# The first half of head pair 0 by tiles, with dilation 16 at its end, in a hybrid decoder layer

**Trace summary.** The page is one execution under the profiler, slowest core; times in us unless marked ns, Lnnn a source line. Parts: engine busy times, 40 slices in busy tenths (PEclk is TensorE's granted clock), DMA queues, the critical chain, the costliest instruction groups (busy, mean ns, idle before and its releaser), DMA issues.

```text
span 1201.0 us, 23698 instructions; the slowest of 8 cores (1182.1 to 1201.0 us)
## 1 busy us (share of the span) xinstructions
PE 905.9 (75%) x8378; PEld 490.1 (41%) x8484; DVE 742.4 (62%) x1314; ACT 526.0 (44%) x809; POOL 50.2 (4%) x77
## 2 busy tenths in 40 slices
PE   2745881996888967889697786787978787768775
PEld 1322350654446543465444543333333343333332
DVE  2424761666667755777445565667675768695786
ACT  0102331563554634546454453554544443444553
POOL 2000010010010100010000000000000000000000
PEclk9886986997899988899898798999999898999897
DMA  9982117157655476443520304314332334332423
GB/s 151 177 165 64 32 29 133 50 102 149 136 81 106 99 137 127 83 96 93 114 67 15 76 28 97 102 53 112 106 110 91 81 112 138 101 113 77 130 91 140
DMA packets 126787, 119.04 MB, mean 99 GB/s; under 512 B 53664, under 2 KB 108208, under 8 KB 124752
## 3 DMA queue, kind: packets, MB, share of 16 engines
q1 hardware_dynamic: 96192, 92.06, 26.9%
q0 software_dynamic: 30480, 25.47, 15.6%
HBM read 108.01 MB, written 34.95 MB: 119 GB/s over the span
## 4 chain that ended last, share of the span: by engine, by line
PE 41%; DVE 19%; DMA 15%; issue 13%; ACT 8%; SPq 2%; DVEq 1%; ACTq 0%; POOL 0%; POOLq 0%
PE ps_u L750 19%; DMA pkva<-arena 5%; PE ps_u L757 5%; PE ps_o L818 4%; PE scores L781 4%; PE ps_u L762 4%; DMA t_rot<-arena 3%; PE ps_d L830 3%; DVE arena L1226 3%; DMA t_v<-arena 2%; ACT arena L957 2%; DMA arena<-t_rot 2%; ACT arena L915 2%; DVE arena L1192 2%; DVE arena L1016 2%
## 5 line engine op out<-in xcount | busy, mean ns | idle before, releaser
L750 PE MATMUL ps_u<-xT_sb,arena 128*128 128x512 bf16 x1508 | 392.8, 409 | 105.9 <-DVE arena L1016 59.8
L915 ACT ACTIVATE arena<-scores 128x1024 bf16<-128x1024 f32 (+1 forms) x236 | 239.5, 1017 | 158.4 <-PE scores L781 156.9
L750 PEld LDWEIGHTS ps_u<-xT_sb,arena 128*128 128x128 bf16 x1600 | 152.4, 103 | 294.1 <-issue 161.2
L1192 DVE TENSOR_TENSOR arena<-arena 128x1024 bf16<-128x1024 bf16 (+1 forms) x236 | 161.1, 683 | 138.5 <-ACT arena L915 137.5
L818 PE MATMUL ps_o<-arena 128*64 128x128 bf16 (+1 forms) x1616 | 103.8, 246 | 70.5 <-DVE arena L1202 38.0
L757 PE MATMUL ps_u<-arena 128*128 128x512 bf16 x498 | 121.8, 389 | 33.6 <-ACT arena L891 13.1
L781 PE MATMUL scores<-arena 64*128 64x128 bf16 (+1 forms) x1616 | 111.9, 256 | 46.5 <-DMA arena<-t_rot 40.1
L762 PE MATMUL ps_u<-arena,xT_sb 128*128 128x128 bf16 x1856 | 126.6, 232 | 13.0 <-DVE arena L1016 11.3
L762 PEld LDWEIGHTS ps_u<-arena,xT_sb 128*128 128x128 bf16 x1856 | 117.0, 105 | 25.8 <-issue 24.3
L818 PEld LDWEIGHTS ps_o<-arena 128*64 128x64 bf16 x1616 | 57.1, 115 | 148.8 <-issue 145.5
L781 PEld LDWEIGHTS scores<-arena 64*128 64x128 bf16 x1616 | 58.7, 115 | 99.5 <-issue 98.6
(11 more groups left out here) (119 smaller groups left out, 794.0 us busy)
## 6 DMA issues: line engine op xcount, KB each, us to landing
arena<-ca SPq DMA_DIRECT2D x48, 256.0 KB, 5.0
arena<-x SPq DMA_DIRECT2D x21, 512.0 KB, 5.1
y<-arena SPq DMA_DIRECT2D x21, 512.0 KB, 3.3
xT_sb<-xT POOLq DMA_DIRECT2D x8, 1024.0 KB, 44.5
arena<-t_v SPq DMA_DIRECT2D x16, 512.0 KB, 5.2
pkva<-arena SPq DMA_DIRECT2D x32, 256.0 KB, 3.3
arena<-ca POOLq DMA_DIRECT2D x48, 128.0 KB, 5.6
xT_sb<-x SPq DMA_DIRECT2D x11, 512.0 KB, 5.0
```

What stands on the lines that cost most here:

```text
L750: mm = e.matmul(bank[:, :], lhsT=w[:, kc, c:c + 128], rhs=xT[:, T, kc, :], start=(kc == 0), stop=(kc == 7))
L915: e.activation(out=pT[i % 2][:, :, lo:], in_=scores[i % 2][:, :, lo:], func=AF.Exp, scale=0.125).then_inc(m_ex.sem, 1)
L1192: e.tensor_tensor(out=p, in0=p, in1=m, op=ALU.mult).then_inc(m_mk.sem, 1)
```

**Old kernel.**

| | us |
|---|---|
| median of three runs | 1203.75 |
| the profiled execution | 1202.66 |
| its span, core 4, the slowest | 1201.0 |
| spans of the eight cores | 1182.1 to 1201.0 |
| TensorE matmuls busy | 905.9 (75%) |
| VectorE busy | 742.4 (62%) |
| ScalarE busy | 526.0 (44%) |
| mean granted TensorE clock, core 4 | 0.898 |

**Computes.**

```python
h = einsum('bsd,de->bse', x, w_in)                  # D_MODEL 1024, one projection
qa, ka, va, ga, qb, kb, vb, gb = split(h)           # mixer A: 8 heads of 64; mixer B: 8 query, 2 KV heads
qa, ka, qb, kb = rope(...)                          # the first 16 of 64 dims of each head
for d in (1, 4, 16):                                # mixer A: three strided patterns
    m, den, o = band_partial(dilate(qa, d), dilate(ka, d), dilate(va, d))   # distances 0..128 in the dilated row
oa = merge(the three, weighted by their denominators)
ob = merge(band_partial(qb, kb, vb), sink)          # window 128, learned sink
mix = concat(oa * silu(ga), ob * silu(gb))
y = layer_norm(ALPHA * x + mix @ w_o)
```

**Modification.** Half (0, 0) is planned anew. The lead has tiles 0 and 1 only, 10 units, in the order RK, V, RQ, K, Q. The steps of tiles 0 to 3 come first, as sets of kind "acc" that end with a copy of both banks into accO and accD. The four residues of dilation 16 come last, as sets of kind "F16" that end with the two adds and the gate; their gate unit projects the tokens of one residue of all four tiles, and their mix writes the same tokens. The units of tiles 2 to 7 are spread over the steps, and so are the four KO units of pair 0, which stood in the first eight steps of half (0, 1) before. Each of the first four tiles has its own stores, row loads and V1 load, and its own semaphores. POOL holds back the inputs of tiles 4 to 7 until RK of tiles 1 to 4 has run, and pair 1's weights until RK of tile 5. The sample's first q, v and k loads move by some steps.

```diff
+    lead = tile(0) + tile(1)          # tile(T): RK, V, RQ, K, Q
+    for T in range(4):
+        add_set(_tile_groups(T, 1) + _tile_groups(T, 4), kind="acc", j=0, H=0, T=T)
+    for r in range(4):
+        add_set(_d16_groups(0, r), kind="F16", j=0, H=0, r=r, T=r)
+        gates.append((len(steps) - 1, ("G", 0, r, 1)))
+    spread(tile(2), 0, 3)
+    spread(tile(3), 3, 7)
+    spread(tile(4), 7, 11)
...
+    spread([("K", 0, 6, 0), ("Q", 0, 6, 0), ("K", 0, 7, 0), ("Q", 0, 7, 0)], 16, 18)
+    spread([("KO", 0, 4 + t, 0) for t in range(4)], 17, 19)
-                if j == 0:
-                    spread([(k, 0, T, 0) for T in range(4, 8) for k in ("RK", "RQ", "V", "K", "Q")], base, base + n - 3)
...
-                spread([u for t in range(4) for u in (("Q", j + 1, t, 0), ("KO", j, 4 + t, 0))], base, base + n16)
+                spread([u for t in range(4) for u in (("Q", j + 1, t, 0), ("KO", j, 4 + t, 0)) if j or u[0] == "Q"], base, base + n16)
...
+                rhs = xT[:, 0:4, kc, T * 128:(T + 1) * 128] if (kind, x) == ("G", 1) else xT[:, T, kc, :]
...
+        elif st["kind"] == "F16":
...
+            for o, bank, acc, name in ((uo, bankO, accO, "uo"), (md, bankD, accD, "ud")):
+                e.tensor_tensor(out=o[:, :].rearrange("p (t m q) -> p t m q", t=4, q=4), in0=bank[:, :].rearrange("p (q t m) -> p t m q", q=4, t=4),
+                                in1=acc.rearrange("p (t r x) -> p r t x", t=4, r=4)[:, r].rearrange("p t (m q) -> p t m q", q=4),
+                                op=ALU.add).then_inc(m_f.sem, 1)
...
         for t in range(8):
+            if t >= 4:
+                e.wait_ge(m_un.sem, m_un.at[("RK", 0, t - 3, 0)])
             e.dma_start(out=xT[:, t], in_=d_xT[t].rearrange("p (k f) -> p k f", k=8)).then_inc(m_xT[t].sem, 16)
...
+        e.wait_ge(m_un.sem, m_un.at[("RK", 0, 5, 0)])
         e.dma_start(out=wA[1], in_=d_wA[1].rearrange("p (k f) -> p k f", k=8)).then_inc(m_wA[1].sem, 16)
...
+        elif kind == "Q" and j == 0 and T < 4:
+            tsl = slice(T * 512, (T + 1) * 512)
+            for b in range(2):
+                e.wait_ge(m_rst[b].sem, m_rst[b].at[("RK" if rbuf[("RK", 0, T, 0)] == b else "RQ", 0, T, 0)])
+            e.wait_ge(m_ea.sem, m_ea.at[u])
+            for n, out in ((0, QT), (1, KT)):
+                for h in range(2):
+                    src = t_rot[n].rearrange("(x h f) t -> h x f t", x=2, h=8)[h][:, :, tsl]
+                    e.dma_start(out=out[64 * h:64 * h + 16, tsl], in_=src).then_inc(m_rows0[T].sem, 16)
+            e.wait_ge(m_vst.sem, m_vst.at[(0, 0, T)])
+            e.dma_start(out=V1[:, 4 * T:4 * T + 4, :], in_=t_v[tsl, :].rearrange("(b p) c -> p b c", p=128)).then_inc(m_v0[T].sem, 16)
```

More of the change, by code:

```diff
@@ L177, in _plan @@
         fill.setdefault(len(steps) + 2 + n // 2, []).append(("O", 0, 7, n))
-    item = [start[(0, 1)] + 3 + n * 104 // 48 for n in range(48)]
+    item = [start[(0, 1)] + 4 + n * 103 // 48 for n in range(48)]
     for j, at in enumerate((start[(0, 0)] + 8, start[(0, 1)] + 17, start[(1, 0)] + 17, start[(2, 0)] + 5)):
@@ L424, in build @@
     m_rkb = tally("b_k_rope_rows_in", 32)
+    m_rows0 = [tally("first_rows_in%d" % t, 64) for t in range(4)]
+    m_v0 = [tally("first_v1_in%d" % t, 16) for t in range(4)]
     m_vst = tally("v_rows_out", 16)
@@ L453, in setkey, with held, gated @@
         return (st["kind"], st["j"], st["r"] if st["kind"] == "d16" else st["T"], st["H"])
-    SETS = [setkey(st) for st in STEPS if st["last"] and st["kind"] != "d16"]
+    def held(st):
+        return st["kind"] in ("d16", "acc")
+    def gated(u):
+        return ("F16", 0, u[2], 0) if u[3] else ("A" if u[0] == "G" else "B", u[1], u[2], u[2] // 4)
+    SETS = [setkey(st) for st in STEPS if st["last"] and not held(st)]
     fnum = {k: n for n, k in enumerate(SETS)}
@@ L558, in build @@
         st = ended(i - 1)
-        if st and st["kind"] != "d16":
+        if st and not held(st):
             m_mix.add(setkey(st))
@@ L571, in build @@
             k = setkey(st)
[L572 removed]
+            if held(st):
                 m_ao.add(k)
                 m_f.add((k, "acc"))
[L575 removed]
+            elif st["kind"] in ("A", "F16"):
                 for o in ("uo", "ud", "u", "m"):
@@ L581, in build @@
                     m_f.add((k, o))
-            if st["kind"] != "d16":
+            if not held(st):
                 m_lr.add((k, 0))
@@ L772, in pe_scores @@
                 e.wait_ge(m_rkb.sem, m_rkb.at[st["T"]])
-        elif ("rows", st["j"], st["H"]) not in seen:
+        elif st["kind"] == "acc":
+            if ("rows", "acc", st["T"]) not in seen:
+                seen.add(("rows", "acc", st["T"]))
+                e.wait_ge(m_rows0[st["T"]].sem, 64)
+        elif st["kind"] != "F16" and ("rows", st["j"], st["H"]) not in seen:
             seen.add(("rows", st["j"], st["H"]))
@@ L789, in pe_pv @@
                 e.wait_ge(m_v1b.sem, m_v1b.at[st["T"]])
+        elif st["kind"] == "acc":
+            if ("v", "acc", st["T"]) not in seen:
+                seen.add(("v", "acc", st["T"]))
+                e.wait_ge(m_v0[st["T"]].sem, 16)
         else:
@@ L794, in pe_pv @@
                 e.wait_ge(m_v16.sem, m_v16.at[key])
-                e.wait_ge(m_v1.sem, m_v1.at[key])
+                if key != (0, 0):
+                    e.wait_ge(m_v1.sem, m_v1.at[key])
         if st["first"] and i:
@@ L904, in act_unit @@
         else:
-            k = ("A" if kind == "G" else "B", j, T, T // 4)
+            k = gated(u)
             if fnum[k]:
```

89 lines of the change are left out of this document (63 added, 26 removed).

**After the run.** Run time went down by 3.2%.

The changed kernel took 1169.53 us as the median of three runs (1161.17 to 1171.8) beside 1203.04 for the kernel before: ratio 0.968, 95% interval 0.963 to 0.974. The quotient of the two medians alone is 0.972, inside that interval. Repeated later on another chip the changed kernel took 1163.80 beside 1204.42, ratio 0.964 (0.959 to 0.970). Forecast were 1162 us, range 1144 to 1186. In some executions the cores of one die run at a lower granted clock and the whole takes some per cent longer (1213.49 us in one here), and every median and ratio of this document leaves those out.

The account below looks back on a forecast made before the run. Two TensorE holes, 15.50 and 22.20 us, were taken as the bound, with scores waiting for rotary rows from DRAM. 1202.7 - 41.6 (earlier step 18) - 4 + 1 + 3 = 1161.1, plus 1.1: 1162 us, range 1144 to 1186.

Parts of the forecast that it names:

- First scores: Start of attention, after tile 0's rows return from DRAM: at 56 us (50 to 66) where it was 100.2.
- First scores to step 18: First scores to step 18's values: 90 us work plus 6, 8, 6 and 5, 115 in all, ending at 171.
- Steps 11 to 15: Eleven units, six rotary: VectorE needs about 35 us, TensorE 27, so 8 us added; VectorE over 80% busy.
- Rows of tiles 1 to 3: Rotary rows after tile 0: nearly covered by the steps; 5 us for late rows, including the half's end.
- rival 1: Rows stay slow and the old pace stays: first scores at 62, 1174 us, or 1184; chance 0.14.
- The hole at 186.7: TensorE's wait at the half's end: 22.2 us become 3 to 5, with V7's store far from the cache loads.
- Rival 2: Hole at the half's end stays open by 15 of 22.2 us, for K7 and Q7 rows: 1174 us; chance 0.08.
- KO units: Four units moved ahead of the next half: 1.83 us each in the work there, 4 us saved behind.
- The clock: The 33 us behind the old hole: clock falls from 0.95 to 0.87 without a pause ahead, 3 us lost.
- The rest of the program: Step 18's values to the end: 4 us less than 988; growth by more than 5 us makes the forecast wrong.
- Rival 3: Gates on bulk loads make inputs late; xT5 to xT7 each holding TensorE 5 us gives 1177 us; chance 0.05.
- Rival 4: SP's serial store and load chain costs 40 us a tile, slower than before: 1230 us; chance 0.05.

Follow-up runs that it names:

- experiment 7: Changed kernel with two KO units later, xT6 let in after Q of tile 3 and wA1 after RK of tile 7: 1177.65 us, ratio 0.970.
- Experiment 5: Kernel before, second group of the sample's V cache loads moved later, three loads instead of six beside the V store: 1204.13 us beside 1211.01, ratio 0.994.
- experiment 4: Changed kernel with four KO units back in the next half: 1164.13 us, ratio 0.965; middle way, two at steps 20 and 22: 1165.07, ratio 0.961.
- Experiment 6: Changed kernel with twelve 2 KB transfers, one behind the other, before the next half's first scores: 1187.54 us, ratio 0.984.
- experiment 1: Changed kernel without POOL's two waits, so all bulk loads are queued at once: 1183.34 us, ratio 0.980.

**Why the prediction was right, and where it was not.**

**First scores.** Forecast 56 with a TensorE wait of about 9 us; measured 54.64 and 7.65. The store took 12.16 us where 10 was taken (and 9 to 12 foreseen for tile 0), the landing 6.27 where 7.1 to 8.2 was taken. Four row loads were issued in 2.71 us, as worked out (2.5). By the rule of the Trainium skill, "DMA: Bandwidth & Descriptors", section "Rules for kernel authors", the small loads had to cost by the prediction's estimate 5 us more at the first tile; here they did not, since the last of the four, issued at 48.2, landed 6.27 us later, faster than either 64 KB landing of before. The 2 us of that estimate are what the Trainium skill, same page, section "Anatomy of one DMA", states for transfers that POOL issues, and these are SP's. The 64 KB loads had other traffic beside them, so no run here compares the sizes alone.

**First scores to step 18.** Forecast 115 us, measured 118.93. Its parts: work 90 plus 6 for low clock, against 98.56 us busy; idle 8 + 6 + 5 = 19, against 20.4. The clock term was mis-sized a little: not one fall but four, after each wait. The unit at 55.50 took 3.38 us in place of 1.90, that at 85.38 3.60, two at 165.48 6.43 in place of 3.73 (the granted clock was at its lower level, 1.2 GHz, for a part of each); with what stands around them and behind the wait at 122.80 some 8 us in place of 6. The granted clock of the ten us from 50 and from 80 (columns as in rows 1):

```profile
50.00:60.00 10.00, 5.36 (x41) 2.99 (x42) 2.09 (x4) 1.73 (x2) 0.53 (x1) 0.66 0.50 128
80.00:90.00 10.00, 5.44 (x41) 2.06 (x36) 2.26 (x5) 2.01 (x3) 0.00 (x0) 0.66 0.39 100
```

Steps 11 to 15 took 36.5 us (forecast 35), but **the reason given for them missed**. VectorE was to be over 80% busy and to bound them; it was busy 26.82 of 36.50 us, 73%. The largest wait there is 4.63 us, at 122.80: ScalarE could not overwrite the V output buffer for V6 until V5's store, 8.05 us long, had landed (the wait of 6.0 us above), so VectorE's cast and the sample's unit came late. The prediction did not look at the output stores. That store left at 112.93, while wA1, let in at 108.46, was landing, and it was quicker when that gate was moved (experiment 7). TensorE was idle 7.1 us in steps 11 to 15, where 8 were counted for VectorE: this term came out by luck. From step 15's values to step 18's 5.5 us are idle, forecast 6, but 2.0 of them are the wait for the next half's rows, which the forecast counted elsewhere.

**Rows of tiles 1 to 3.** "Nearly covered", 5 us: measured 4.56 at tile 2 plus 1.99 at the half's end, 6.6. Tile 2's wait comes from xT6, whose gate opens just as these rows leave: with that gate moved it is gone on all cores (experiment 7). It is what rival 1 described, at one tile in place of all. Tile 1's and tile 3's rows cost nothing on this core; on cores 1 and 3 they cost 2.2 to 2.3 and 2.1 to 2.6 us, and tile 2's nothing.

**The hole at 186.7.** Forecast 3 to 5 us in place of 22.2, measured 1.99. Experiment 5 bears the mechanism out as far as it goes: with three cache loads in place of six the store takes half as long and 12.6 us of hole stay. With V7 at step 13 and the KO units back in the next half (experiment 4) 5.2 us stay, and with the KO units in between 2.0. Rival 2 fell.

**KO units.** The forecast had them at 7.3 us ahead of the boundary and 4 back behind it. Measured with and without: 7.2 ahead (170.7 against 163.5), 5.0 behind (24.4 against 19.4), and their difference of 2 to 3 us is below what the ratios tell. That 7.2 meets 7.3 is partly luck: it is what is left after the wait for rows that the units shorten, from 5.2 to 2.0 us. The units themselves took some 10 us of TensorE: 3.73 and 6.43 us for the two pairs, the second in part at the lower clock.

**Strided adds, forecast +1.** All eight took 0.69 us, no more than contiguous ones; the term is 0:

```profile
L1275 DVE TENSOR_TENSOR arena<-ps_o,arena 128x512 f32<-128x512 f32 x4 | 2.7, 685 | 2.4 <-PE ps_d L868 2.4
L1275 DVE TENSOR_TENSOR arena<-ps_d,arena 128x512 f32<-128x512 f32 x4 | 2.7, 679 | 0.0
```

**The clock, forecast +3.** This step missed. With the pause closed the 33 us behind it were to fall from 0.95 to 0.87; they had 0.95. Experiment 6 shows the other side: a long pause gives nothing. With 22.2, 2.0 and 26.8 us of wait ahead, the windows behind have 0.95, 0.95 and 0.96: here the level does not follow the length of the pause.

**The rest of the program.** The time from step 18's values to the end was to grow by no more than 5 us. The sum had it unchanged (-4, +1 and +3), the list of signs 4 us shorter. On core 4 of this execution it grew by 8.3 (from 988.36 to 996.63), and by the prediction's own last sentence that speaks against it. Within it the stretch from step 26 to 235 grew by 12.5 (943.8 against 931.3). The 8.3 us are most of the 9.8 by which this execution (1171.8) missed the forecast. The traces of all eight cores show what it is: over the cores of one execution the stretch from step 26 to 235 scatters by 8 to 21 us; its mean was 927.2 when the changed kernel ran again, and 930.5 and 930.8 in the two kernels that keep the old order. The 925.9 and 932.4 of the first comparison are the two sides of that scatter. Taken over executions, the rest costs nothing measurable. Why one execution's cores differ was not found.

**Rivals.** Rival 3 (the gates make inputs late) fell: no wait for xT_sb behind the first. Rival 5 (no change) fell with the ratio. Rival 4 (a serial chain of 40 us a tile) did not occur with the gates; experiment 1 shows what it looks like, one tile's two hops of 47 us (from the store at 33 to scores at 80), and even then the kernel is 2% faster than before, since it happens once and not four times.

**What to carry to other kernels.**

A round trip through DRAM is two latencies and an issue, and each depends on what bulk load is in flight at that moment: order the units so that the consumer's rows leave early, and let bulk loads in only when their consumer needs them, checked against every small transfer under way at that instant. Moving fixed work across a boundary at which TensorE is nearly full brought nothing here that the timings can tell. Compare a stretch over all cores and a second execution before a loss of 1% in it is given a cause.

**What the runs showed of the hardware.**

- SP's own issues stalled while POOL's bulk loads filled the DMA engines: 6.38, 6.22 and 5.79 us for issues that took 0.3 to 1.9 us in the changed kernel, while POOL's queue held 94.3% of the engines' time (52 to 70 us; 81.3% in the 6 us before).
- In that state three 128 KB transfers needed 32 to 34 us to land; with the gates the rotary store issued at 67.97 took 4.21 us.
- A VectorE add of 128x512 f32 out of PSUM, read strided, took 0.69 us, as the contiguous one.
- TensorE's waits of 7.65 and 4.56 us were each followed by one unit near the lower clock (3.38 and 3.60 us in place of 1.90), so such a wait cost 1.5 and 1.7 us beyond its own length in that unit alone.
- One 512 KB store of V took 18.76 us beside six cache loads of POOL, 9.64 beside three and 3.4 with none near.
